# Second expert mixture: token rows fetched from device memory by an index list and transposed, in place of products with selection matrices

### What is the reference?

```python
def hier_moe(h, w_rg, b_rg, w_re, b_re, w_gate, w_up, w_down):   # h: 256 x 1024
    ...                                  # expert (two per token) and gate from the router
    rows = jnp.zeros((n_blocks * MOE_BLOCK, d), h.dtype).at[dest].set(h[tok_sorted])
    def expert_block(args):
        xb, e = args
        return (jax.nn.silu(xb @ w_gate[e]) * (xb @ w_up[e])) @ w_down[e]
    out = lax.map(expert_block, ...)
    contrib = (out[dest] * gate_sorted[:, None]).astype(h.dtype)
    return jnp.zeros((n_tok, d), h.dtype).at[tok_sorted].add(contrib)
```

### Which lines change?

The normed tokens are also stored to device memory (`normed_rows`). For each pair but the first, three small products put the token number of each slot into a column of PSUM (a slot without a token gets 1024); VectorE turns it into integers, GpSimd fetches the rows by that list (numbers over 255 are skipped) into `xrow`, and TensorE transposes them. The first pair, and rounds for experts with over 64 tokens, keep the selection products. Some semaphores of early loads are merged as well.

```diff
+    t[:, C_TOK] = i - NOTOKEN
+    t[:, C_TOK + 1] = i + P - NOTOKEN
+    t[:, C_TOK + 2] = NOTOKEN
...
+                def slot_tokens(g):
+                    pe.wait_ge(*at("m2_G", g + 1))
+                    tok = [table[:, C_TOK + i:C_TOK + i + 1] for i in range(3)]
+                    chain(ps[:, 2, 0:1], [(m_G[:, 0, :], tok[0]), (m_G[:, 1, :], tok[1]), (ident, tok[2])])\
+                        .then_inc(inc("m2_tok"), 1)
+                def rows_turned(g):
+                    pe.wait_ge(*at("y_rows", 32 * NT + 16 * g))
+                    for k in range(KC):
+                        last = nc.tensor.transpose(ps[:, 2 + k // 4, (k % 4) * P:(k % 4 + 1) * P], xrow[:, k * P:(k + 1) * P], ident)
+                        if k % 4 == 3:
+                            last.then_inc(inc("m2_gath"), 1)
+                    pe.wait_ge(*at("m2_added", 2 * g - 1))
+                    pe.wait_ge(*at("m2_Gc", g + 1))
+                    for t in range(NT):
+                        last = nc.tensor.transpose(ps[:, 7, t * P:(t + 1) * P], m_Gc[:, t, :], ident)
+                    last.then_inc(inc("m2_gcd"), 1)
...
                         for k in range(KC):
                             if part == 0 and k % 4 == 0:
                                 pe.wait_ge(*at("m2_xg", 2 * (R * G_ + p) + k // 4 + 1))
+                            if part == 0 and k == 5 and x == "m":
+                                if p < PAIRS - 1:
+                                    slot_tokens(p + 1)
+                                else:
+                                    pe.sem_inc(sem("m2_tok"), 1)
...
+                    elif x == "m":
+                        rows_turned(p + 1)
                     else:
                         gather(p + 1, 1 - b)
...
                         select(p + 1)
                         weigh(p + 1)
+                        if x == "m":
+                            ve.wait_ge(*at("m2_tok", p + 1))
+                            V.tensor_copy(idx_p[:, 1 - b:2 - b], ps[:, 2, 0:1]).then_inc(inc("m2_idx"), 1)
...
             po.wait_ge(*at("xn_ready", 28))
+            po.dma_start(rows2.rearrange("(t p) d -> p t d", p=P), xn).then_inc(inc("x_rows"), 16)
+            G.memset(xrow, 0.0).then_inc(inc("x_clear"), 1)
...
+            po.wait_ge(*at("x_rows", 80))
+            po.wait_ge(*at("x_clear", 2))
+            for g in range(1, PAIRS):
+                po.wait_ge(*at("m2_idx", g))
+                if g > 1:
+                    po.wait_ge(*at("m2_gath", 2 * g))
+                G.indirect_dma_start(xrow, None, rows2, bass.IndirectOffsetOnAxis(ap=idx_p[:, g % 2:g % 2 + 1], axis=0),
+                                     bounds_check=S - 1, oob_is_err=False).then_inc(inc("y_rows"), 16)
```

More of the change, by code:

```diff
@@ L46 @@
 C_SEL = C_REM + 8
-N_CONST = C_SEL + 16
+C_TOK = C_SEL + 16
+N_CONST = C_TOK + 8
+NOTOKEN = 1024
 C1_ROT, C1_COS, C1_SIN, C1_MASK = 0, 128, 384, 640
@@ L337, in build @@
         sloty = nc.dram_tensor("slot_rows", (NOROW + 1, D), F32).ap()
+        rows2 = nc.dram_tensor("normed_rows", (S, D), F32).ap()
+        xrow = area(8192, D)
+        idx_p = ctx.enter_context(nc.sbuf_tensor("idx_p", [P, 2], mybir.dt.int32))
         idx_x = ctx.enter_context(nc.sbuf_tensor("idx_x", [P, 4], mybir.dt.int32))
@@ L1323, in _ @@
                     last.then_inc(inc("k_ss"), 1)
-            pe.wait_ge(*at("wba_in", 16))
+            pe.wait_ge(*at("decay_in", 48))
             pe.wait_ge(*at("k_rs", 1))
@@ L2197, in _ @@
                                 over(colA("ln_mix_odd", 2 * b, 2), S), ALU.mult).then_inc(inc("poolT_copied"), 1)
-            ve.wait_ge(*at("pool_scale_in", 16))
+            ve.wait_ge(*at("row_gains_in", 32))
             for c in range(2):
@@ L2228, in _ @@
             done(V.memset(lams[:, 7:8], 0.0), "res_ready")
-            ve.wait_ge(*at("fgrow_in", 16))
+            ve.wait_ge(*at("row_gains_in", 32))
             norm_result(5, fgrow.rearrange("p (a b) -> p a b", a=4), ("res_half", "res_ready"))
@@ L2267, in _ @@
             ve.wait_ge(*at("ba_proj", 1))
-            ve.wait_ge(*at("dt_in", 32))
+            ve.wait_ge(*at("decay_in", 48))
             ba = ps[:, 7, 0:64].rearrange("p (t n) -> p t n", t=4)
@@ L3000, in _ @@
             po.dma_start(rw1, ins["router_w"][0].rearrange("(k p) e -> p k e", p=P)).then_inc(inc("router1_in"), 16)
-            po.dma_start(brow, ins["pool_scale"].to_broadcast([P, D])).then_inc(inc("pool_scale_in"), 16)
-            po.dma_start(fgrow, ins["final_g"][None, :].to_broadcast([P, D])).then_inc(inc("fgrow_in"), 16)
-            po.dma_start(wba[:, :, :], ins["w_ba"]).then_inc(inc("wba_in"), 16)
+            po.dma_start(brow, ins["pool_scale"].to_broadcast([P, D])).then_inc(inc("row_gains_in"), 16)
+            po.dma_start(fgrow, ins["final_g"][None, :].to_broadcast([P, D])).then_inc(inc("row_gains_in"), 16)
+            po.dma_start(wba[:, :, :], ins["w_ba"]).then_inc(inc("decay_in"), 16)
             G.memset(ysb, 0.0).then_inc(inc("x_clear"), 1)
@@ L3013, in _ @@
             G.memset(un_GcT[:, 1, :, :], 0.0).then_inc(inc("m1_zeroed"), 1)
-            po.dma_start(alog, ins["dn_a_log_2"][0].rearrange("a b -> (a b)")[None, :].to_broadcast([P, 8])).then_inc(inc("dt_in"), 16)
-            po.dma_start(dtb, ins["dn_dt_bias_2"][0].rearrange("a b -> (a b)")[None, :].to_broadcast([P, 8])).then_inc(inc("dt_in"), 16)
+            po.dma_start(alog, ins["dn_a_log_2"][0].rearrange("a b -> (a b)")[None, :].to_broadcast([P, 8])).then_inc(inc("decay_in"), 16)
+            po.dma_start(dtb, ins["dn_dt_bias_2"][0].rearrange("a b -> (a b)")[None, :].to_broadcast([P, 8])).then_inc(inc("decay_in"), 16)
             po.wait_ge(*at("xn_ready", 20))
```

### What did one profiled run look like?

The page is one execution under the profiler, slowest core; times in us unless marked ns, Lnnn a source line. Parts: engine busy times, 40 slices in busy tenths (PEclk is TensorE's granted clock), DMA queues, the critical chain, the costliest instruction groups (busy, mean ns, idle before and its releaser), DMA issues.

```text
span 2388.1 us, 40531 instructions
## 1 busy us (share of the span) xinstructions
PE 2297.0 (96%) x18682; PEld 1349.4 (57%) x18682; DVE 611.0 (26%) x1056; ACT 299.4 (13%) x504; POOL 169.4 (7%) x186
## 2 busy tenths in 40 slices
PE   7999999899999999999999889899999999999998
PEld 5657777544444444555454668885768544444443
DVE  1540002210101010110111256751634332222223
ACT  1220000100000000000000143313333100000000
POOL 2000000100000000000000004340202000000000
PEclk9999999999999999999999999999999999999999
DMA  8576423799999999999998500022123579999995
GB/s 336 234 309 259 176 88 132 282 392 416 408 417 414 401 425 404 418 404 420 406 417 347 235 1 1 1 107 106 71 106 144 198 302 427 428 429 426 429 427 234
DMA packets 60938, 691.20 MB, mean 289 GB/s; under 512 B 7363, under 2 KB 13214, under 8 KB 16478
## 3 DMA queue, kind: packets, MB, share of 16 engines
q1 hardware_dynamic: 53104, 671.77, 68.6%
q0 software_dynamic: 4208, 13.93, 1.6%
q10 hardware_dynamic: 3454, 2.85, 0.4%
HBM read 678.95 MB, written 9.57 MB: 288 GB/s over the span
## 4 chain that ended last, share of the span: by engine, by line
PE 86%; DVE 6%; DMA 4%; ACT 2%; issue 1%; POOL 0%; SPq 0%; DVEq 0%; POOLq 0%; ACTq 0%
PE ps L756 23%; PE ps L944 22%; PE ps L960 11%; PE ps L1043 9%; PE ps L1063 5%; DMA ring<-in_moe_wu 4%; PE ps L1261 3%; PE ps L1030 3%; PE ps L1427 2%; ACT arena L2561 1%; PE ps L1598 1%; PE ps L1603 1%; PE ps L1224 1%; PE ps L1437 1%; DVE arena L2244 1%
## 5 line engine op out<-in xcount | busy, mean ns | idle before, releaser
L944 PE MATMUL ps<-ring,arena 128*32 128x448 f32 x6144 | 585.5, 540 | 10.4 <-DMA ring<-in_moe_wu 9.0
L944 PEld LDWEIGHTS ps<-ring,arena 128*32 128x32 f32 x6144 | 217.7, 110 | 362.9 <-issue 357.8
L756 PE MATMUL ps<-hT,ring 128*128 128x256 f32 (+1 forms) x1680 | 401.1, 398 | 6.0 <-issue 6.0
L756 PEld LDWEIGHTS ps<-hT,ring 128*128 128x128 f32 x1680 | 321.2, 192 | 87.3 <-issue 47.9
L2561 ACT ACTIVATE arena<-ps 128x512 f32<-128x512 f32 (+6 forms) x199 | 105.9, 566 | 1691.8 <-PE ps L944 777.7
L960 PE MATMUL ps<-ring,arena 128*32 128x256 f32 x5376 | 298.0, 381 | 3.5 <-DMA ring<-in_moe_wd 3.5
L960 PEld LDWEIGHTS ps<-ring,arena 128*32 128x32 f32 x5376 | 191.8, 110 | 113.1 <-issue 19.4
L1892 DVE TENSOR_TENSOR arena<-arena,ps 128x672 f32<-128x672 f32 x32 | 45.0, 1407 | 546.7 <-ACT arena L2561 546.7
L1043 PE MATMUL ps<-ring,arena 128*64 128x512 f32 x672 | 146.9, 592 | 0.0
L1063 PE MATMUL ps<-ring,arena 128*64 128x512 f32 x352 | 113.3, 595 | 0.9 <-DVE res L1967 0.9
L1043 PEld LDWEIGHTS ps<-ring,arena 128*64 128x64 f32 x672 | 48.7, 137 | 95.5 <-issue 95.5
(11 more groups left out here) (414 smaller groups left out, 1951.6 us busy)
## 6 DMA issues: line engine op xcount, KB each, us to landing
ring<-in_moe_wg SPq DMA_DIRECT2D x64, 1792.0 KB, 11.2
ring<-in_moe_wu SPq DMA_DIRECT2D x64, 1792.0 KB, 15.4
ring<-in_moe_wd SPq DMA_DIRECT2D x32, 2048.0 KB, 16.2
ring<-in_moe_wd SPq DMA_DIRECT2D x32, 1536.0 KB, 15.9
ring<-in_w_exp_up SPq DMA_DIRECT2D x22, 2048.0 KB, 16.6
ring<-in_w_exp_down SPq DMA_DIRECT2D x22, 2048.0 KB, 19.9
ring<-in_w_exp_gate SPq DMA_DIRECT2D x20, 2048.0 KB, 17.4
ring<-in_w_in SPq DMA_DIRECT2D x14, 2048.0 KB, 10.3
```

What stands on the lines that cost most here:

```text
L756: last = mm(outp, l, r, start=(i == 0), stop=(i == n - 1))
L944: last = mm(o_, x_[:, 4 * h + k, r, :], gu[:, :, k, q, :], start=(h == 0 and k == 0), stop=(h == 1 and k == 3))
```

### What were the times without the change?

| what | value |
|---|---|
| time, median of 3 (lowest to highest) | 2390.22 us (2389.43 to 2393.63) |
| the profiled execution's own time | 2389.93 us |
| its span | 2388.1 us |
| TensorE matmuls busy over the span | 2297.0 us (96%) |
| second mixture: first gate product, last scatter's end | 1920.5 us, 2379.9 us |
| stretch 2172 to 2228 us: TensorE busy, share of the DMA engines, rate | 56.00 of 56.00 us, 1.00, 427 GB/s |
| stretch 1920 to 1948 us: the same | 27.50 of 28.00 us, 0.70, 290 GB/s |
| stretch 1948 to 1976 us: the same | 28.00 of 28.00 us, 0.95, 396 GB/s |

### What was expected?

It took the second mixture's loads as the bound: up blocks near 2350 us, plus 4.9 for fetches, less 1.4, land near 2353.7; then 6.9, 3.65 and 1.1 give 2365.4 instead of 2369.1, so 2386.5 us, range 2380 to 2398.

### Did it help?

New time over old: 1.0022, so close to no change.

The changed kernel takes 2395.21 us (median of 15 executions, 2389.13 to 2398.89) against 2390.19 us (15 executions): the ratio is 1.0022, with a 95% interval of 1.0015 to 1.0029. It is slower by 5.0 us. The profiled execution took 2394.80 us, its span is 2393.0 us.

What follows compares the result with a forecast made beforehand.

Steps and rivals of the forecast that it cites:

- TensorE would go from 28.64 to 26.7 us a pair: Second mixture: without 3.57 us of selection, with transposes and slot numbering added, TensorE saves 1.9 us a pair.
- Numbering the slots: Second mixture, each pair but the first: six short passes that number the slots, estimated at 0.7 us a pair.
- the eight transposes: Second mixture, each pair but the first: eight added transposes on TensorE, priced at 0.94 us.
- the loads then bind: Second mixture: 26.7 us a pair against 29.4 of loads, so the lead goes and TensorE waits for weights.
- early releases win back 1.4 us: First pairs of the second mixture: earlier releases win back 1.4 us at most of the loads' time.
- they landed near 2350 before: End of the second mixture, kernel before: last up blocks land at 2350 us, 9.8 us before the last weights.
- Fetching two rows for each of 256 tokens is 2.1 MB more, 4.9 us: Second mixture's DMA loads: the fetched rows add 2.1 MB, which costs 4.9 us.
- an uneven spread: Rival, second mixture: rows spread unevenly over DMA engines cost less than queued fetches; no size or chance of its own.
- fetches could queue behind the weights and land after 23.1 us: Rival, second mixture: a pair takes 37.1 us, 127 us more in all, about 2517 us; slower overall got 0.26.
- nothing outside the second mixture would move: Unspoken: the forecast sum has terms for the second mixture only, none for work ahead of it or the program's end.

### Why was the prediction wrong?

The forecast was 2386.5 us, with 2380 to 2398 as range; 2395.21 us lies inside the range, but the kernel became slower by 0.22% where a gain of 3.7 us was forecast. "The stage" below runs from the second mixture's first gate product to the start of its last up product.

The main cause: in the second mixture the weights' loads set the pace, so TensorE's 27 us of spared time were worth 5.0 us, and the fetched rows cost 7.6 us on the same DMA engines (stage 443.0 us before, 438.0 with the fetches left out, 445.6 after). Another 0.9 us comes at the program's end. The rest lies ahead of the stage. There the table of constants, made 32 bytes a partition wider to hold three columns, is the one part of the change that was seen to cost time (eight unused columns on the unchanged kernel alone: 0.18%, 0.08 to 0.29); how much of the changed kernel's loss is its doing is not settled.

Between the two profiled executions the forecast missed by 8.6 us (3.7 won on paper, 4.9 lost): 6.3 in the stage, 0.9 behind it and 1.4 ahead of it. Of the 6.3, 4.1 are up blocks that landed later in the stage than forecast (437.3 us instead of 433.2) and 1.9 are slower last up products.

**That TensorE would go from 28.64 to 26.7 us a pair: right.** The trace has 26.85 us. Numbering the slots takes 0.76 us (0.7 forecast), the eight transposes 0.87 (0.94).

**That the loads then bind: right.** The DMA engines were at a share of 1.00 before. After, TensorE never waits for rows, but waits for up weights from the eighth pair on (first until 2118.6 us). In the saturated stretch one pair's weights take 29.8 us; with no fetch 29.5, with all 128 rows a pair 30.8 (worked out from the weights' transfer records). Stretches of the kernel after (us, busy times, granted clock, DMA share, GB/s):

```profile
1948.00:1976.00 28.00, 28.00 (x132) 10.91 (x130) 8.16 (x17) 1.58 (x3) 1.01 (x1) 1.00 1.00 426
...
2172.00:2228.00 56.00, 51.41 (x238) 21.17 (x236) 14.51 (x29) 3.16 (x6) 1.98 (x2) 1.00 1.01 426
```

TensorE fell from 56.00 to 51.41 us busy of 56, and the rate stayed at 426 GB/s. The Trainium skill, page "DMA: Bandwidth & Descriptors", section "Specifications", names 435 GB/s as the ceiling of the way into on-chip memory; this trace agrees with a steady 426 to 429.

**That early releases win back 1.4 us: right.** Counted from the first gate product, the last up blocks landed 430.8 us into the stage before (issue at 2328.62 us plus 22.7), and 429.6 with the fetches left out: 1.2 us earlier. That they landed near 2350 before was 1.3 us too early; it was 2351.3.

**"Fetching two rows for each of 256 tokens is 2.1 MB more, 4.9 us": the step that failed in the stage.** The same blocks land 437.3 us into the stage after, so the fetches delay them by 7.7 us. The records account for 5.9: 484 rows of 0.165 us, which are 5.0 us over 16 engines, and 1,676 records of 4 bytes, most of them skipped slots, of 0.009 us, 0.9 us more. The forecast priced the bytes of the rows alone. The remaining 1.8 us are most likely that the engines fall out of step. With a row for every slot, an even load, nothing remains: the records account for 20.4 us, and the blocks land 19.6 us later than without fetches. And from the 256th last to the last record of the weights 13.9 us pass after, 11.6 without fetches and 12.1 where every slot fetches a row. The prediction named an uneven spread as a rival, but gave it no price in its sum. Which engines take more is not shown; a list that filled the first 32 slots of each pair did not help (the blocks landed at 438.6 us).

**The last wait can cost clock: not in the forecast.** TensorE stands still for 2.75 us before the last up products, and in this trace its granted clock is lower when it resumes. The stretches after (columns as above):

```profile
2359.00:2361.00 2.00, 1.68 (x4) 0.60 (x6) 0.00 (x0) 0.00 (x0) 0.00 (x0) 0.59 0.90 385
2361.00:2363.00 2.00, 2.00 (x8) 0.80 (x6) 0.00 (x0) 0.00 (x0) 0.00 (x0) 0.55 0.84 352
2363.00:2365.00 2.00, 2.00 (x12) 0.79 (x10) 0.00 (x0) 0.00 (x0) 0.00 (x0) 1.00 0.44 180
```

0.59 and 0.55 are means over the change from 1.2 to 2.4 GHz. The up products took 8.78 us instead of 6.87: 1.9 us. But the same wait does not always do this. With the table 64 bytes wider TensorE stood still for 2.74 us, and the up products that began at 2363.91 us took 7.09 us at the full clock (its chain, then a stretch):

```profile
2331.57 32.21 DMA ring<-in_w_exp_up
2363.78 0.14 issue
2363.91 7.09 PE ps L1076 x32
...
2364.00:2366.00 2.00, 2.00 (x10) 0.80 (x12) 0.00 (x0) 0.00 (x0) 0.00 (x0) 1.00 0.92 393
```

The fixed list and the row for every slot show 7.09 us as well; without fetches it was 8.78 and with the narrow table 8.55. So 1.7 of the 1.9 us are a clock that fell in three of six traces. Up products that start 0.7 us later in the stage and run 1.9 longer are the 2.6 us of the changed kernel; with the fetches left out they start 6.9 us earlier and run 1.9 longer, which are the 5.0 won. Both traces hold the lower clock, so the 7.6 us between them do not come from it.

**That fetches could queue behind the weights and land after 23.1 us: did not happen.** Fetches landed 11.0 us after issue, while weights issued around them took 30. A fetch's records are spread over some 6 us, one between two of the weights' 16 KB records: the queues take turns, record by record (with a row for every slot, over eight in ten of 953 rows are followed within 10 ns by a weight's record, and no more than by chance by another row). The Trainium skill, "DMA: Bandwidth & Descriptors", section "Queues, rings and completion order", says that each engine goes round-robin over the queues it has work for; the trace agrees with its 11.0 beside 30 us. The Trainium skill has a turn there last for a whole packet, of about 9 to 17 descriptors; the measurement differs, with one record to a turn.

**That nothing outside the second mixture would move: the other step that failed, unspoken.** At the end of the program, GpSimd's closing drain takes 5.69 us after and 4.38 before, and it now ends 0.8 us after the last store has been waited for, where before it ended first. It is 4.46 us long with the fetches left out, and from the last up product's start to the end 25.5 us pass in all five kernels that fetch rows by the list, 24.6 to 24.7 in the six that do not: 0.9 us.

Ahead of the stage, side parts alone (store, cleared buffer, wider table, merged semaphores, with the selection products kept) cost 0.20% (0.11 to 0.29) with a stage of 443.0 us. Merged semaphores alone cost 0.04% (-0.07 to 0.15); the on-chip table made wider with eight unused columns, and nothing else, cost 0.15% (0.06 to 0.25). The first mixture's loads fill the DMA engines as the second's do (share 1.01 from 480 to 1290 us), and TensorE waits for them there. Before, of up weights alone (us in total, times, longest us):

```profile
PE ps L944 <- DMA ring<-in_moe_wu: 9.0, 5, 5.3
```

After:

```profile
PE ps L952 <- DMA ring<-in_moe_wu: 13.1, 12, 5.6
```

With all that lies behind the table moved, the 1024-byte transfers into the arena take 0.074 to 0.078 us instead of 0.064 to 0.066; 2,688 of them at 0.010 us more are 1.7 us of 16 engines. Beside that the 16384-byte transfers took up to 1.7% longer (0.652 to 0.663 us), and no run here shows why. The changed kernel with a narrow table has fast small transfers again and is still 0.17% over (0.08 to 0.26): 2.0 us are its stage (445.0 us), 0.9 its end, and the rest cannot be told from chance. The parts do not add up well, either: side parts of 0.20%, 2.6 us of stage and 0.9 of end would make 0.35%, where the changed kernel measured 0.22 (0.15 to 0.29). So the table's share in it stays open.

### What carries over to other kernels?

Where the DMA engines are full, work that TensorE is spared is worth about the distance between the landing of the last weights and their use (here 5.9 us of 27), and whatever fetches the data instead is paid in full and beyond its bytes: 7.7 us here, with 5.9 in the records of rows and skipped entries. Find that distance in the trace first; then leave out the new transfers for one run, which tells the most the change could win. And a few more columns in a buffer move every buffer behind it: run the unchanged kernel with the padding alone before crediting or blaming a change of 0.2%.

### What did the runs show of the hardware?

- Thirty-two unused bytes a partition ahead of the arena made 1024-byte transfers into it 12 to 16% longer (0.074 to 0.075 us instead of 0.064 to 0.066), and 64 bytes in the changed kernel left them as long (0.0745); the unchanged kernel lost 0.15 to 0.18%.
- A skipped entry of an indirect transfer still leaves a 4-byte record of 0.009 us (1,676 of them with 484 rows fetched, 240 with a row for every slot), in turn with the weights' records.
- After a wait of 2.75 us TensorE ran its next products with a granted clock of 0.59 and 0.55 over 4 us, 1.7 us dearer than at the full clock; this was so in three of six traces with that wait.
- GpSimd's closing drain took 4.38 us with 45 transfers issued by GpSimd in the program, 4.46 with 46 and 5.69 with 61.
